# Paired diagonal key blocks, a last output block in two column halves, blocks 12 to 15 finished on VectorE, and a new order of all items

**Trace summary.** How to read it: one execution, slowest core, us unless ns; L and a number is a source line. 1 busy time by engine, 2 the same in 40 slices (tenths; PEclk the granted TensorE clock), 3 DMA queues, 4 the chain that set the end, 5 groups by cost and what they waited for, 6 DMA issues and landing times.

```text
span 629.0 us, 12214 instructions; the slowest of 8 cores (623.8 to 629.0 us)
## 1 busy us (share of the span) xinstructions
PE 586.7 (93%) x4221; PEld 309.3 (49%) x4282; DVE 290.3 (46%) x525; ACT 304.0 (48%) x464; POOL 210.2 (33%) x211
## 2 busy tenths in 40 slices
PE   3998999999999999999999988799999999999993
PEld 1443444455555465555554553344444444477781
DVE  1123215213655456645655468732225346365476
ACT  2111111368797878777977663322123315424342
POOL 7000000003252315322533647364212222235974
PEclk9999999999999999999999999999999999999997
DMA  9996171012301112221011644529400033033432
GB/s 169 165 153 118 34 139 31 14 51 54 79 18 45 48 38 31 75 55 36 6 41 28 101 81 123 101 34 202 100 33 35 1 113 123 0 135 135 140 129 102
DMA packets 28192, 48.98 MB, mean 78 GB/s; under 512 B 6079, under 2 KB 19428, under 8 KB 27748
## 3 DMA queue, kind: packets, MB, share of 16 engines
q0 software_dynamic: 8592, 19.20, 19.4%
q1 hardware_dynamic: 19540, 28.98, 15.1%
HBM read 50.13 MB, written 8.39 MB: 93 GB/s over the span
## 4 chain that ended last, share of the span: by engine, by line
PE 73%; DMA 9%; issue 5%; DVE 4%; ACT 4%; POOL 4%; SPq 1%; POOLq 0%; DVEq 0%; ACTq 0%
PE pd L528 43%; PE pd L641 9%; PE pd L692 9%; PE pd L621 5%; DMA xT<-xt 5%; PE pd L583 4%; DMA bcp<-b_conv_proj 2%; PE pd L611 2%; DMA wout<-w_out 2%; DVE upad L975 1%; ACT th L736 1%; POOL xT L1116 1%; ACT pT L766 1%; ACT osb L774 1%; PE pd L649 1%
## 5 line engine op out<-in xcount | busy, mean ns | idle before, releaser
L766 ACT ACTIVATE pT<-pd 128x1024 bf16<-128x1024 f32 (+3 forms) x160 | 138.4, 900 | 38.1 <-PE pd L621 33.1
L528 PE MATMUL pd<-xT,wg 128*128 128x512 bf16 (+1 forms) x629 | 116.6, 336 | 2.4 <-DVE th L849 1.9
L813 ACT ACTIVATE sg<-pd 128x512 f32<-128x512 f32 (+1 forms) x80 | 39.1, 509 | 100.5 <-PE pd L528 76.8
L528 PEld LDWEIGHTS pd<-xT,wg 128*128 128x128 bf16 x640 | 62.4, 98 | 51.4 <-issue 3.0
L1207 POOL TENSOR_TENSOR mergedT<-sg,sg 128x512 bf16<-128x512 f32 (+1 forms) x40 | 46.9, 1175 | 104.5 <-DVE sg L1040 52.0
L641 PE MATMUL pd<-vaug,pT 128*128 128x130 bf16 x1088 | 80.2, 221 | 1.6 <-ACT osb L774 1.3
L528 PE MATMUL pd<-xT,wh 128*128 128x512 bf16 x310 | 74.1, 379 | 4.8 <-DVE oaT L1028 1.9
L641 PEld LDWEIGHTS pd<-vaug,pT 128*128 128x128 bf16 x1088 | 64.6, 98 | 27.8 <-issue 20.2
L736 ACT ACTIVATE th<-pd 128x512 f32<-128x512 f32 x48 | 28.4, 600 | 65.3 <-PE pd L528 51.7
L692 PE MATMUL pd<-wout,mergedT 128*128 128x512 bf16 x249 | 56.2, 379 | 0.6 <-DMA wout<-w_out 0.2
L528 PE MATMUL pd<-xT,wab 128*128 128x512 bf16 x251 | 56.1, 379 | 0.3
(11 more groups left out here) (124 smaller groups left out, 723.2 us busy)
## 6 DMA issues: line engine op xcount, KB each, us to landing
xres<-x SPq DMA_DIRECT2D x16, 512.0 KB, 5.8
y<-hres SPq DMA_DIRECT2D x14, 512.0 KB, 3.0
u<-upad SPq DMA_DIRECT2D x192, 33.8 KB, 1.9
wg<-w_gate POOLq DMA_DIRECT2D x8, 512.0 KB, 6.4
wh<-w_head POOLq DMA_DIRECT2D x3, 768.0 KB, 7.8
u<-upad SPq DMA_DIRECT2D x64, 33.7 KB, 1.9
wab<-w_ab POOLq DMA_DIRECT2D x4, 512.0 KB, 17.4
xT<-xt POOLq DMA_DIRECT2D x2, 1024.0 KB, 32.8
```

The source lines that it names most:

```text
L528: ins = e.matmul(out, left(c), right(c), start=(c == 0), stop=(c == n - 1))
L766: e.activation(out=pT[i % 4][:, :, 0:ncol], in_=src[:, :, 0:ncol], func=AF.Exp, scale=SCALE).then_inc(signals["exp"], 1)
L813: e.activation(out=sg[p][plan.sg[ti, lo, m]][:, 0:w], in_=ps[plan.bank["mg", ti, lo, m][p]][:, 0:w], func=AF.Sigmoid).then_inc(signals["si ...
```

**Timings so far.**

| | before |
|---|---|
| time, median of 3 (lowest to highest) | 630.32 us (629.94 to 631.82) |
| the profiled execution's own time; its span on the slowest core | 630.66 us; 629.0 us |
| span of the eight cores | 623.8 to 629.0 us |
| busy: TensorE, VectorE, ScalarE, GpSimd | 586.7, 290.3, 304.0, 210.2 us |
| TensorE busy in 0 to 16 us, and in 16 to 100 us | 6.18 and 80.34 us |
| TensorE and ScalarE busy in 140 to 320 us (attention) | 172.48 and 145.89 us |
| TensorE busy in 320 to 380 us, and in 380 to 410 us | 56.09 and 23.83 us |
| TensorE busy in 410 to 600 us (merge) | 188.91 us |
| TensorE busy in 600 to 629 us | 19.39 us |

**Task.**

```python
# per core: x (2048, 1024); 4 heads of 2 x 64; bias by distance; conv width 31; all token mixing causal
q, k, v, g_attn, glu, g_conv, gates = split(x @ w_in)        # w_in (1024, 5632)
s = q_i @ k_i.T / 8 + rel_bias[bucket(q_pos - k_pos)]        # i = 1, 2; masked to k_pos <= q_pos
o = (softmax(s_1) - lam * softmax(s_2)) @ v                  # per head, v of size 128
o = rms_norm(o, subln_w) * (1 - 0.2) * silu(g_attn)
y_attn = o @ w_attn_proj                                     # (2048, 1024)
a, b = split(glu)
u = silu(layer_norm(causal_depthwise_conv(a * sigmoid(b)))) * silu(g_conv)
y_conv = u @ w_conv_proj + b_conv_proj
merged = sigmoid(gate_attn) * y_attn + sigmoid(gate_conv) * y_conv
out = merged @ w_out
return layer_norm(2 ** 0.25 * x + out) * post_ln_g + post_ln_b
```

**Change tried.** The diagonal steps of every tile go from four to three: the key blocks with 384 and with 128 queries share one pair of banks, one exponential and one item of value matmuls, and this step comes before the one with 256 queries. STEPS has 144 entries in place of 160. The last output block computes its first column half with all eight matmuls, then its second half; VectorE takes residual and sum of each half by themselves, and ScalarE the squares of each half. Blocks 12 and 13 get their offset on VectorE in place of GpSimd. Block 14 gets its last two operations, in place of ScalarE and GpSimd, in one VectorE instruction per half, as block 15 has it before. The order of the items on TensorE, ScalarE, VectorE and GpSimd is new throughout (two of the strings are shown in part), and so are the lists of banks and slots.

```diff
--- before
+++ after
-STEPS = [(h, t, j) for h, t in TILES for j in range(4 * t + 4)]
+
+
+def key_blocks(h, t):
+
+    whole = [(h, t, ((j, 0),)) for j in range(4 * t + 1)]
+    return whole + [(h, t, ((4 * t + 1, 0), (4 * t + 3, 384))), (h, t, ((4 * t + 2, 0),))]
+
+
+STEPS = [s for tile in TILES for s in key_blocks(*tile)]
+LAST = {(h, t): n for n, (h, t, _) in enumerate(STEPS)}
...
     "dve": (
-        "0Xvvqgvvuvq1q2u3v46quv5guvuuuuuu7u8uuuuuygqyyyrlodsmrlgfoFTdsmCfqCFCMrqCloTdVsmfFqrlyTodgsAmAUqfUyFATUgyrAlodsmfFryoldgTsmfqFCMCrCClgTodVUsm"
...
-        "RWwWwijwWhwWRijhRiwWjHWwWhwWwHwWRnizzjRnizjzEE"),
+        "0Xvvqgvuvqvq213u4gvu6vqu5vuu7uuu8uuuuuuuygqyyyrlodsmrlgfoFTdsmCMfqFCCqrloTdVsmqfFrlyoTCdAgsmqAyUUfFTgAAUyrlodsmfFryoldgTsmCCCfqFCrMlogTdVUsm"
...
+        "iwWwWhjwhWWRwijhRwiHDWjhwWwWwHWwWDRnizPjzREnEizzjEE"),
     "pool": (
...
-        "mxxxmmmmrmrmmrmrmmmmrmrmrmmrmmmmrmrmmGmrGDmDmrmGmDmGrDmmrDmmmDrZZr"),
+        "cxmmmmmmrmrmmrmmmrmmrrmrmmmrmmmmrmmGrmmrDGmDmGmrDGmrmDrmmmmmrr"),
...
-UNIT_BANKS = "45474765676767674567436565643764736365364546333333333333333333333333333333333333333333334536734567"
-TH_SLOTS = "3032110320222210120021103000210302220232103213011202130231023120"
-GATE_SLOTS = "0123203103123210"
+UNIT_BANKS = "45474745656764574747435465653454747376367356333333333333333333333333333333337333333333334536734567"
+TH_SLOTS = "0020232100230110120230123100210323123232001120122102120231023120"
+GATE_SLOTS = "0123203101323012"
...
-           "H": each("gain2", (12, 13)), "D": each("add_dve", range(8)), "n": [("neg", a), ("neg", b)],
-           "z": [("cent", a, 0), ("cent", a, 1), ("cent", b, 0), ("cent", b, 1)], "E": [("ends", b, 0), ("ends", b, 1)]}
+           "H": each("gain2", (12, 13)), "D": each("add_dve", (*range(8), 12, 13)), "n": [("neg", a), ("neg", b)],
+           "z": [("cent", a, 0), ("cent", a, 1), ("cent", b, 0), ("cent", b, 1)], "E": [("ends", a, 0), ("ends", a, 1), ("ends", b, 0), ("ends", b, 1)], "P": [("resid0", b)]}
...
-            "G": each("gain_pool", range(8, 12)), "D": each("add_pool", range(8, 14)), "Z": [("added", a, 0), ("added", a, 1)]}
+            "G": each("gain_pool", range(8, 12)), "D": each("add_pool", range(8, 12))}
...
             wait_emptied(("var", t))
             chain(ps[FB][:, :], lambda c: onesdiv[:, :], lambda c: ysq[:, c, :], 4).then_inc(signals["var"], 1)
-        def near(i):
-
-            h, t, j = STEPS[i]
+        def near(t, j):
+
             return (128, 256) if j == 4 * t - 1 else (0, 128) if j == 4 * t + 3 else (0, 256) if j >= 4 * t else None
         def scores(steps):
             for i in steps:
-                if near(i) is not None:
-                    h = STEPS[i][0]
-                    lo, hi = near(i)
+                h, t, parts = STEPS[i]
+                if near(t, parts[0][0]) is not None:
                     q.wait_ge("bt8", 1)
                     wait_emptied(("scores", i))
                     for bank in plan.bank["scores", i]:
-                        e.matmul(ps[bank][:, 0:hi - lo], anti[:, :], BT8[:, h, lo:hi], start=True, stop=False, skip_group_check=True)
+                        for j, at in parts:
+                            lo, hi = near(t, j)
+                            e.matmul(ps[bank][:, at:at + hi - lo], anti[:, :], BT8[:, h, lo:hi], start=(at == 0), stop=False, skip_group_check=True)
             for i in steps:
-                h, t, j = STEPS[i]
+                h, t, parts = STEPS[i]
                 hs = h % 2
-                c0 = 128 * max(0, j - 4 * t)
                 q.wait_ge("q", no["q", h, t])
-                q.wait_ge("k", no["k", h, j // 4])
+                q.wait_ge("k", no["k", h, parts[0][0] // 4])
                 wait_emptied(("scores", i))
-                for c, bank in enumerate(plan.bank["scores", i]):
-                    pr = slice(c * 64, (c + 1) * 64)
-                    ins = e.matmul(ps[bank][:, 0:512 - c0], kT[hs][pr, j * 128:(j + 1) * 128], qT[hs][pr, t * 512 + c0:(t + 1) * 512],
-                                   start=near(i) is None, stop=True, skip_group_check=True)
+                for j, at in parts:
+                    c0 = 128 * max(0, j - 4 * t)
+                    for c, bank in enumerate(plan.bank["scores", i]):
+                        pr = slice(c * 64, (c + 1) * 64)
+                        ins = e.matmul(ps[bank][:, at:at + 512 - c0], kT[hs][pr, j * 128:(j + 1) * 128], qT[hs][pr, t * 512 + c0:(t + 1) * 512],
+                                       start=near(t, parts[0][0]) is None, stop=True, skip_group_check=True)
                 ins.then_inc(signals["scores"], 1)
         def pv(i):
-            h, t, j = STEPS[i]
-            r = max(0, j - 4 * t)
+            h, t, parts = STEPS[i]
             q.wait_ge("setup", 1)
-            q.wait_ge(*(("v_act", no["v_act", j]) if j in V_ACT else ("v_dve", no["v_dve", j])))
+            for j, at in parts:
+                q.wait_ge(*(("v_act", no["v_act", j]) if j in V_ACT else ("v_dve", no["v_dve", j])))
             q.wait_ge("exp", no["exp", i])
-            for bank in ACC if j == 0 else (None,):
-                if bank is not None:
-                    by = plan.emptied["pv", i][ACC.index(bank)]
-                    if by is not None:
-                        q.wait_ge(by[0], no[by])
-                for c in range(2):
-                    for rr in range(r, 4):
-                        own, col, first = acc_place(c, rr)
-                        if bank not in (None, own):
-                            continue
-                        ins = e.matmul(ps[own][:, col:col + 130], pT[i % 4][:, c, (rr - r) * 128:(rr - r + 1) * 128], vaug[:, j, h, :],
-                                       start=(j == 0 and first), stop=(j == 4 * t + rr), skip_group_check=True)
+            for j, at in parts:
+                r = max(0, j - 4 * t)
+                for bank in ACC if j == 0 else (None,):
+                    if bank is not None:
+                        by = plan.emptied["pv", i][ACC.index(bank)]
+                        if by is not None:
+                            q.wait_ge(by[0], no[by])
+                    for c in range(2):
+                        for rr in range(r, 4):
+                            own, col, first = acc_place(c, rr)
+                            if bank not in (None, own):
+                                continue
+                            ins = e.matmul(ps[own][:, col:col + 130], pT[i % 4][:, c, at + (rr - r) * 128:at + (rr - r + 1) * 128], vaug[:, j, h, :],
+                                           start=(j == 0 and first), stop=(j == 4 * t + min(rr, 2)), skip_group_check=True)
             ins.then_inc(signals["pv"], 1)
...
-            for c0, c1 in ((0, KC - 1), (KC - 1, KC)):
+            for c0, c1 in ((0, KC - 1), (KC - 1, KC)) if k < NTB - 1 else ((0, KC),):
                 for hf in range(2):
                     for c in range(c0, c1):
                         q.wait_ge("mt", no["mt", ti, lo, c])
                         q.wait_ge("wo%d" % c, 16)
                         ins = e.matmul(ps[bk[hf]][:, :], mergedT[ti % 2][:, c, r * 128:(r + 1) * 128], wout[:, c, hf * 512:(hf + 1) * 512],
                                        start=(c == 0), stop=(c == KC - 1))
+                    if k == NTB - 1 and hf == 0:
+                        ins.then_inc(signals["out_half"], 1)
             ins.then_inc(signals["out"], 1)
...
             elif kind == "exp":
                 i, = a
-                h, t, j = STEPS[i]
-                ncol = 512 - 128 * max(0, j - 4 * t)
+                h, t, parts = STEPS[i]
+                j, at = parts[-1]
+                ncol = at + 512 - 128 * max(0, j - 4 * t)
...
-                e.activation(out=junk[k % 2][:, :], in_=hres[k % NSL][:, :], func=AF.Square, scale=D ** -0.5,
+                part = slice(512 if k == NTB - 1 else 0, D)
+                e.activation(out=junk[k % 2][:, part], in_=hres[k % NSL][:, part], func=AF.Square, scale=D ** -0.5,
                              accum_out=bst[k % NSL][:, 2:3]).then_inc(signals["sqr"], 1)
-            elif kind == "nrm":
+            elif kind == "sqr0":
+                k, = a
+                q.wait_ge("pv", len(STEPS))
+                q.wait_ge("sqr", no["sqr", k - 2])
+                q.wait_ge("resid0", 1)
+                e.activation(out=junk[k % 2][:, 0:512], in_=hres[k % NSL][:, 0:512], func=AF.Square, scale=D ** -0.5,
+                             accum_out=halves[:, 2:3]).then_inc(signals["sqr0"], 1)
+            else:
+                assert kind == "nrm", kind
...
+            elif kind == "resid0":
+                k, = a
+                sl = k % NSL
+                q.wait_ge("xres%d" % (k % NXR), 16 * (k // NXR + 1))
+                q.wait_ge("y%d" % sl, 16 * (k // NSL))
+                q.wait_ge("out_half", 1)
+                e.scalar_tensor_tensor(out=hres[sl][:, 0:512], in0=xres[k % NXR][:, 0:512], scalar=ALPHA, in1=ps[plan.bank["out", k][0]][:, :],
```

(101 more changed lines are left out.)

**After the run.** The kernel now needs 1.1% less time.

The changed kernel took 623.80 us (median of 4 runs, 623.38 to 624.78), against 630.32 us before. The ratio to the kernel before, on the same chip, is 0.9887 (95% interval 0.9869 to 0.9905): faster by 6.5 us by the two medians and by about 7 us by the ratio. Executions in which the cores of a die ran at a lower granted clock (one of four before, 732.58 us) are left out of the medians and ratios here.

A forecast was written before the change was run, and what follows sets the result against it. The prediction took TensorE to bound the kernel, busy for 586.7 of 629.0 us. Its terms summed as 630.3 - 1 (attention) - 1.5 (start) - 0.5 (end) = 627.3 us, range 623.8 to 630.9.

The forecast's parts named there:

- The attention term: Attention stage: 1 us gained, as ScalarE's shorter exponentials may return part of their time through TensorE's other waits.
- the start term: Near 60 us: 1.5 us gained of TensorE's 2.5 us wait for VectorE's copy to qT, by the new order.
- the end term: End of the kernel: 0.5 us gained by a half-width last residual (1.22 to 0.7 us), mostly consumed by VectorE's added work.
- The merging removes no matmul, so it can only shorten waits: TensorE, diagonal steps: busy for 586.7 of 629.0 us, so merging was to gain only through shorter waits.
- ScalarE's saving: Exponentials of the 16 tiles: 812 and 389 ns become 1028 ns, 2.8 us less ScalarE time in all.
- to end slower at 633.0 us: Slower case, chance 0.16: longer merged exponential, new slots and banks open 0.2 us waits per tile; late data loses early gain.
- Nothing was counted for the end of attention and the merge stage: TensorE's 6.2 us idle between 380 and 410 us: hangs on the convolution branch's chain, not shortened, so no gain.

**Why the prediction was right on the direction and too small.**

The forecast was 627.3 us, range 623.8 to 630.9: 3.0 us faster, 1 us of it from attention, 1.5 us from the start, 0.5 us from the end. The kernel took 623.8 us, ratio 0.9887 (0.9869 to 0.9905), at the very edge of that range; that it lies inside is in part luck, as two of the four executions took 623.38 and 623.52 us. Faster was right, but the gain was more than twice the 3.0 us forecast. The attention term was a third of what came, the start term isn't shown, and the end term was right.

**The main cause of the measured outcome** is attention: from the first scores to the last value matmul 255.77 us before and 252.44 us after, 3.3 of the 5.1 us that the stages after the start show. 2.28 us of it is TensorE's busy time for the same 2522 matmuls. TensorE spends about 0.1 us where matmuls of one shape (128 rows; 64 rows for the scores; 32 columns for the convolution) give way to another, and there are 205 such changes in place of 225. Four kernels lie on one line: with 205, 216, 225 and 247 changes TensorE was busy for 245.66, 246.91, 247.94 and 249.95 us, 0.09 to 0.11 us for each. The kernel with 247 differs from the changed one only in that the bias matmuls of two neighbouring steps aren't grouped; it took 626.8 us. At 0.1 us the 20 changes are about 2 us. The other 1.05 us is idle time of TensorE; how it divides between the order and ScalarE's shorter work wasn't separated.

A fifth kernel, the changed one with the merging undone, has 225 changes too, but was busy for 250.44 us and lies off this line. It stops for waits 47 times in attention, against 27, 32, 25 and 23 of the four (with 225, 216, 205 and 247 changes). Ahead of each wait the tail of a matmul, 0.16 us, counts as busy time. Changes that fall on no wait are 191 in the changed kernel, 207 before, 194 with the merging alone, 235 with the bias apart and 201 with the merging undone. At 0.1 us for each of these and 0.16 us for each wait, the last four should be busy for 1.9, 1.4, 4.1 and 4.5 us more than the changed kernel; they were for 2.28, 1.25, 4.29 and 4.78 us. That is an estimate from their traces, and no run tests the tail alone.

**"The merging removes no matmul, so it can only shorten waits" was the step that failed.** The first half is right, the second isn't: fewer steps need fewer runs of scores, and each run costs two changes of shape. A look at the starts in TensorE's timeline would have shown it before: 0.32 us for one pair of scores and 0.54 us for two. The 1 us counted for attention was a third of the 3.3 us.

**Merging and order act together.** With the merging alone in the old order the kernel took 631.3 us, ratio 1.0022 (1.0006 to 1.0038): 9 changes of shape less saved 1.03 us of busy time, and idle time rose by 1.38 us. The new order on top, with the merging kept, takes 1.25 us of busy and 2.43 us of idle time away. With the merging undone in the new order it took 637.1 us, 7.4 us of the longer attention idle. Whether an order fitted to four steps could do as well wasn't tried.

**ScalarE's saving was sized well, and what it returned is known only in part.** The prediction took 2.8 us of shorter exponentials (812 and 389 ns into 1028) from the durations and let part of it return. ScalarE's busy time in attention fell by 2.97 us, and by 1.73 us with the merging alone. With two exponentials again in the merged step it rose by only 1.2 us, as neighbouring instructions overlap; attention got 0.66 us longer, and the kernel took 623.5 us. In proportion, 2.97 us would be worth 1.6 us (an estimate) against the 1 us that was counted, but this is worked out from less than half of the saving. Longer waits of TensorE by the longer merged exponential, the way in which it was to end slower at 633.0 us, stayed small: the scores waited for exponentials for 0.9 us in 4 waits after the change and 0.6 us in 2 before, and in attention TensorE was idle for 6.78 us after and 7.83 us before.

**The start was to give 1.5 us: the wait went, and what that gave stays open.** The wait for VectorE's copy to qT near 60 us was read from one core, with 2.5 us; the kernel before had it on six of its eight cores, with 0.2 to 2.5 us. In the five profiled kernels with the new start no core has it. With the order of the start put back into the changed kernel three cores had it, with up to 1.2 us. That kernel took 623.5 us, ratio 0.9914 (0.9891 to 0.9937), so no loss is shown, but its attention happened to be 0.4 us shorter, and the interval leaves room for 1 or 2 us.

The first scores came, as a mean of the eight cores, at 115.2 to 116.2 us in three kernels with the old start and at 114.9 to 115.4 us in five with the new one. On the latest core they came at 118.8, 117.6 and 116.9 us, and at 116.1 to 116.6 us. The time goes by the slowest core, so this scatter counts: of the 7.1 us between the slowest cores' spans (629.0 and 621.9 us), 2.5 us lie ahead of the first scores. How much of that is the new order and how much the draw of one execution wasn't separated.

**Nothing was counted for the end of attention and the merge stage.** The first was right within 0.25 us. The merge stage got 0.94 us shorter, all but 0.09 us of it idle time of TensorE: its waits for VectorE between 386 and 420 us went from 1.8 us in 2 waits to 1.0 us in 1.

**The end was to give 0.5 us and gave 0.54 us.** The time from the last matmul to the end went from 9.56 to 9.02 us. With the old merge stage and end put back the kernel took 624.9 us, and this time was 9.6 us again. The mechanism was the one foreseen; the timeline of the end after the change, core 5:

```profile
613.16 0.68 DVE L1078 SCALAR_TENSOR_TENSOR hres<-xres,pd 128x512 f32<-128x512 f32 x1
...
613.76 0.74 DVE L1131 SCALAR_TENSOR_TENSOR hres<-xres,nmr,lnb 128x512 f32<-128x512 f32 x1
613.94 0.63 ACT L835 ACTIVATE junk<-hres 128x512 bf16<-128x512 f32 x1 [0.62 <-DVE hres L1078]
...
614.48 0.19 ACT L835 ACTIVATION_READ_ACCUMULATOR junk<-hres 128x1 f32 x1
614.55 0.74 DVE L1131 SCALAR_TENSOR_TENSOR hres<-xres,nmr,lnb 128x512 f32<-128x512 f32 x1
...
615.34 1.40 DVE L1122 SCALAR_TENSOR_TENSOR xres<-hres,nmr,lng 128x512 f32<-128x512 f32 x2
616.66 0.21 DVE L1098 SCALAR_TENSOR_TENSOR bst<-bst,halves 128x1 f32<-128x1 f32 x1
617.01 0.55 POOL L1251 TENSOR_TENSOR nmr<-bst,mhalf 128x1 f32<-128x1 f32 x1 [3.37 <-DVE bst L1098]
617.66 1.41 DVE L1131 SCALAR_TENSOR_TENSOR hres<-xres,nmr,lnb 128x512 f32<-128x512 f32 x2 [0.80 <-POOL nmr L1251]
```

The last residual takes 0.68 in place of 1.22 us. The squares are summed at 614.67 us, but the statistics that need them start at 616.66 us: VectorE has the two final halves of block 14 and the two products of block 15 first. GpSimd is free (idle for 3.37 us ahead of its last power), so the wait moved from GpSimd to VectorE.

**What to carry to other kernels.**

Where matmuls with different tile shapes alternate, count the changes of shape in the order of the items and price them by the starts in the timeline (a run of one against a run of two); grouping and merging pay there even if no matmul goes away. A merged step and the order around it are one change: put into an order fitted to the old steps, the saving can come back as waits. Count the waits when busy times are compared, as the tail of the last matmul ahead of each counts as busy. Before a wait at the start is counted on, read it on all eight cores, and look at how much the arrival differs between them.

**What the hardware showed that was not expected.**

- A change between matmuls with 128 and with 64 rows cost 0.09 to 0.11 us on TensorE, in both directions, and the profile counts it as busy time. The tail of a matmul ahead of a wait, 0.16 us, counts as busy time too.
- Two exponentials in a row took less than the sum of their durations: the one after 768 columns started 0.70 us after it, with 0.84 us as its duration, and 16 extra instructions added 1.2 us of busy time where their durations say 2.8 us.
- The first scores came at times up to 4.8 us apart on the eight cores of one execution (114.0 to 118.8 us), though each core does the same work.
